# 24 of 128 expert score tiles are computed before the expert loop, which begins with turns that only use stored scores; modulation sums run from turn 30 on

### Which function is being tuned?

```python
def peer(h, wq, subkeys, u_tab, v_tab):           # 8 heads, 128 x 128 experts
    def one(xt):
        q = (xt @ wq).reshape(t, PEER_HEADS, 2, PEER_DKEY // 2)
        s1 = jnp.einsum('thd,nd->thn', q[:, :, 0], subkeys[0])
        s2 = jnp.einsum('thd,nd->thn', q[:, :, 1], subkeys[1])
        v1, i1 = lax.top_k(s1, PEER_TOPK)
        v2, i2 = lax.top_k(s2, PEER_TOPK)
        cand = v1[..., :, None] + v2[..., None, :]    # flattened to 256
        cidx = i1[..., :, None] * PEER_NKEYS + i2[..., None, :]
        sc, pos = lax.top_k(cand, PEER_TOPK)
        ids = jnp.take_along_axis(cidx, pos, axis=-1)
        g = jax.nn.softmax(sc, axis=-1)
        a = jax.nn.gelu(jnp.einsum('thkd,td->thk', u_tab[ids], xt))
        return jnp.einsum('thk,thkd->td', g * a, v_tab[ids])

def modulation(cond, w_mod_l, b_mod_l):           # six parts of 1024
    m = jax.nn.silu(cond) @ w_mod_l + b_mod_l
    return jnp.split(m[:, None, :], 6, axis=-1)
```

### What was edited?

Class `Scores` holds rings of `u` rows, the two parts, the score's PSUM tile and 32 stored activations. Eight tiles are scored beside the queries, seven beside the choice, nine beside the gates, and six at the entry of the loop. In turns 0 to 26 the loop makes no score; from turn 27 on it scores three turns ahead. The rings of query weights go from three to two. The two parts of the modulation that TensorE summed beside the choice become sums of VectorE in the loop: five parts, one step in two turns, from turn 30 on. All gates go through DRAM, in eight blocks of 32 tokens, and come back eight first keys at a time. In the diff below the parts with the memory layout are left out.

```diff
-KEY_STEPS = modulation_steps([(0, 5), (1, 5)])
-KEY_RING = RAW * UNIT // D
...
-EXPERT_STEPS = modulation_steps([(1, 3), (1, 4), (1, 2)])
+ROW_PARTS = [(0, 5), (1, 5), (1, 2)]
+COLUMN_PARTS = [(1, 3), (1, 4)]
+EXPERT_STEPS = modulation_steps([*ROW_PARTS, *COLUMN_PARTS])
...
+U_RING = 4
+ACTS = 32
+AHEAD = ACTS - 2
+LEAD = 3
+BESIDE_QUERIES = PH
+BESIDE_CHOICE = 7
+BESIDE_GATES = 9
+AFTER_KEYS = BESIDE_QUERIES + BESIDE_CHOICE
+AFTER_GATES = AFTER_KEYS + BESIDE_GATES
...
+class Scores:
+    def __init__(self, nc, ctx, b, a):
+        sb = lambda n, s, dt=F32: ctx.enter_context(sbuf(nc, n, s, dt))
+        self.b, self.a = b, a
...
+    def load(self, eng, those):
+        for e in those:
+            if e >= U_RING:
+                eng.wait_ge(self.low_made, e - U_RING + 1)
+            eng.dma_start(self.rows[:, e % U_RING, :], self.a["peer_u_turned"][e]).then_inc(self.row_in[e % U_RING], 16)
+    def high(self, act, e):
+        act.wait_ge(self.row_in[e % U_RING], 16 * (e // U_RING + 1))
+        if e >= 2:
+            act.wait_ge(self.scored, e - 1)
+        act.activation(self.hi[:, e % 2, :], self.rows[:, e % U_RING, :], ACT.Copy).then_inc(self.high_made, 1)
+    def low(self, eng, e):
+        eng.wait_ge(self.high_made, e + 1)
+        if e:
+            eng.wait_ge(self.low_made, e)
+        eng.tensor_tensor(self.lo[:, e % 2, :], self.rows[:, e % U_RING, :], self.hi[:, e % 2, :].bitcast(F32),
+                          ALU.subtract).then_inc(self.low_made, 1)
+    def score(self, pe, out, e):
+        b = self.b
+        pe.wait_ge(self.low_made, e + 1)
+        if e >= 2:
+            pe.wait_ge(self.kept, e - 1)
+        for k in range(KD):
+            c = slice(k * P, k * P + P)
+            last = product(pe, out, self.hi[:, e % 2, c], self.lo[:, e % 2, c],
+                           b.hhi[:, k, 0:TOK], b.hlo[:, k, 0:TOK], k == 0, k == KD - 1)
+        last.then_inc(self.scored, 1)
+    def keep(self, act, out, e, weighed=None):
+        act.wait_ge(self.scored, e + 1)
+        if e >= ACTS:
+            act.wait_ge(weighed, e - ACTS + 1)
+        act.activation(self.acts[:, e % ACTS, :], out, ACT.Gelu_apprx_tanh).then_inc(self.kept, 1)
...
                     pool.tensor_tensor(b.wlo[:, n % b.low_spl, :], b.wraw[:, n % RAW, :],
                                        b.whi[:, n % b.spl, :].bitcast(F32), ALU.subtract).then_inc(split, 1)
+                    u.low(pool, n - NORM_AHEAD)
+                for e in range(PH - NORM_AHEAD, BESIDE_QUERIES + 2):
+                    u.low(pool, e)
...
                 for g in range(G):
                     if g % 2 == 0 and NORM_AHEAD <= g // 2 + 1 < PH:
                         unit(g // 2 + 1)
+                    if g == 0:
+                        u.high(act, 0)
+                        u.high(act, 1)
...
+                    if g % 2:
+                        u.keep(act, pu[:, g // 2 % 2, 0:TOK], g // 2)
+                        u.high(act, g // 2 + 2)
+                for e in range(BESIDE_QUERIES, AFTER_KEYS):
+                    u.keep(act, pu[:, e % 2, 0:TOK], e)
+                    u.high(act, e + 2)
+                    if e == BESIDE_QUERIES:
+                        choice.exponentials(act, 0)
+                for n in range(1, choice.decisions):
                     choice.exponentials(act, n)
...
+                rows_left = list(range(BESIDE_QUERIES + 2, AFTER_KEYS + 2))
+                def next_low():
+                    if rows_left:
+                        u.low(dve, rows_left.pop(0))
+                dve.wait_ge(split, PH - NORM_AHEAD)
                 for n in range(choice.decisions):
-                    choice.decide(dve, b, link, n)
+                    choice.decide(dve, b, link, n, next_low)
                     choice.second_keys(dve, n)
+                    next_low()
                     if n:
                         choice.finish(dve, link, n - 1)
                 choice.finish(dve, link, choice.decisions - 1)
+                while rows_left:
+                    next_low()
...
-                score(G - 1)
-                pe.wait_ge(spread, 1)
-                pe.wait_ge(q_copied, G)
-                for n, (i, _, _, k) in enumerate(KEY_STEPS):
-                    pe.wait_ge(gate_in[n % KEY_RING], 16 * (n // KEY_RING + 1))
-                    for c in range(2):
-                        cs = slice(c * 512, c * 512 + 512)
-                        if k < KD:
-                            last = pe.matmul(sums[i][:, c, :], condition[:, k, :], rows[:, n % KEY_RING, cs],
-                                             start=(k == MOD_BLOCKS[0]), stop=(k == MOD_BLOCKS[-1]),
-                                             skip_group_check=True)
-                        else:
-                            last = pe.matmul(sums[i][:, c, :], b.ones[0:1, :], rows[0:1, n % KEY_RING, cs],
-                                             start=False, stop=False, skip_group_check=True)
-                    last.then_inc(gate_used, 1)
-                pe.wait_ge(gate_kept, 1)
+                    if g == G - 1:
+                        score(g)
+                    if g % 2:
+                        u.score(pe, pu[:, g // 2 % 2, 0:TOK], g // 2)
+                for e in range(BESIDE_QUERIES, AFTER_KEYS):
+                    u.score(pe, pu[:, e % 2, 0:TOK], e)
                 choice.turn(pe, b)
...
+V_RING = 4
+GATE_BLOCK = 32
+GATE_BLOCKS = TOK // GATE_BLOCK
+GATE_BUFFERS = 3
+CHUNK = 8
+CHUNKS = 2
...
+    after = [(7 * j + 6) | 1 for j in range(BESIDE_GATES)]
...
+                first_u = AFTER_KEYS + U_RING
+                u.load(sp, range(first_u, first_u + 2))
+                for e in range(V_RING):
+                    load_v(b, a, l, sp, e, v_in)
+                for block in range(GATE_BLOCKS):
+                    i = block % GATE_BUFFERS
+                    sp.wait_ge(stored, PER_BLOCK * (block + 1))
+                    sp.dma_start(b.gates[block], gate_buffer(b, i)).then_inc(gates_out[i], 16)
+                    if block:
+                        u.load(sp, [first_u + 1 + block])
...
+                    if g in after:
+                        e = AFTER_KEYS + after.index(g)
+                        u.score(pe, pu[:, e % 2, 0:TOK], e)
...
+                    block, place = divmod(pair, PER_BLOCK)
+                    i, n = block % GATE_BUFFERS, 2 * GROUP * place
                     act.wait_ge(summed, 2 * pair + 2)
+                    if place == 0 and block >= GATE_BUFFERS:
+                        act.wait_ge(gates_out[i], 16 * (block // GATE_BUFFERS))
                     src = ps[:, pair % PS].rearrange("p g (n i) -> p i (g n)", n=GROUP)
-                    for gm, first_key, end in kept_in[t]:
-                        last = act.activation(gm[:, :, n:n + 2 * GROUP], src[:, first_key:end, :], ACT.Copy)
-                    last.then_inc(stored, 1)
+                    act.activation(gate_buffer(b, i)[:, :, n:n + 2 * GROUP], src, ACT.Copy).then_inc(stored, 1)
                     for j, before in enumerate(first_by_act[:-R1A]):
                         if before // 2 == pair:
                             first_rows(j + R1A)
-                act.wait_ge(stored, PAIRS)
-                for q in range(4):
-                    act.wait_ge(gates_out[q], 16)
-                act.activation(gate_rows(b)[:, 1], gm1_first[:, 0:GATE_RING, :], ACT.Copy).then_inc(kept, 1)
+                    if 2 * pair + 1 in after:
+                        e = AFTER_KEYS + after.index(2 * pair + 1)
+                        u.keep(act, pu[:, e % 2, 0:TOK], e)
+                        u.high(act, e + 2)
...
+                    if g in after[1:]:
+                        u.low(dve, AFTER_KEYS + after.index(g) + 1)
+                u.low(dve, AFTER_GATES + 1)
...
+    turn_of = [AHEAD + 2 * n for n in range(len(EXPERT_STEPS))]
+    loads_ahead = 6
+    done_at = [turn_of[MOD_STEPS * (i + 1) - 1] + 2 for i in range(len(ROW_PARTS) + len(COLUMN_PARTS))]
+    spreads = {done_at[i] + c: (i, c) for i in range(len(ROW_PARTS)) for c in range(2)}
+    spread_turns = sorted(spreads)
+    columns_at = done_at[-1]
...
+                first_u = AFTER_GATES + U_RING
+                u.load(sp, range(first_u, first_u + 2))
+                for i in range(GATE_BUFFERS):
+                    sp.wait_ge(gates_out[i], gates_stored(i))
+                for chunk in range(CHUNKS):
+                    load_gates(b, sp, chunk, g_in)
+                u.load(sp, range(first_u + 2, AHEAD + 2 + U_RING))
...
+                def keep(e):
+                    u.keep(act, pu[:, e % 2, 0:TOK], e, weighed)
+                    if e + 2 < E:
+                        u.high(act, e + 2)
+                def turn(s):
+                    e = s + 1
+                    if AHEAD <= s + LEAD < E:
+                        keep(s + LEAD)
+                    if e < E:
+                        act.wait_ge(weighed, e + 1)
+                        if e >= 2:
```

(120 more changed lines are left out.)

222 lines of the change are left out of this document (71 added, 151 removed).

### What does the profiler show before the change?

How to read it: one execution, slowest core, us unless ns; L and a number is a source line. 1 busy time by engine, 2 the same in 40 slices (tenths; PEclk the granted TensorE clock), 3 DMA queues, 4 the chain that set the end, 5 groups by cost and what they waited for, 6 DMA issues and landing times. The chain is left out here.

```text
span 1895.2 us, 24408 instructions; the slowest of 8 cores (1858.9 to 1895.2 us)
## 1 busy us (share of the span) xinstructions
PE 1669.6 (88%) x8971; PEld 1354.8 (71%) x8971; DVE 1251.1 (66%) x2304; ACT 791.1 (42%) x1241; POOL 298.4 (16%) x275
## 2 busy tenths in 40 slices
PE   2789888988978899999999999999989988885776
PEld 2667667877937789999999999998978766663111
DVE  5665774675999755566666666665564657676865
ACT  1322644433208644444444444444443366451111
POOL 0240030003408400000000000000004120025662
PEclk7889978999989999999999999999999988766777
DMA  9775533762330797777777777765436436739995
GB/s 271 224 232 176 157 100 129 274 233 92 116 100 7 284 312 241 226 234 243 242 232 229 246 233 236 228 206 169 137 129 204 158 123 214 267 126 309 314 318 205
DMA packets 110432, 387.40 MB, mean 204 GB/s; under 512 B 18945, under 2 KB 30505, under 8 KB 96489
## 3 DMA queue, kind: packets, MB, share of 16 engines
q1 hardware_dynamic: 84089, 316.60, 50.9%
q0 software_dynamic: 15120, 55.06, 8.7%
q10 hardware_dynamic: 11104, 14.17, 2.8%
HBM read 368.80 MB, written 19.09 MB: 205 GB/s over the span
## 5 line engine op out<-in xcount | busy, mean ns | idle before, releaser
L221 PE MATMUL ps_act<-h_hi,u_hi 128*128 128x256 f32 x1024 | 292.5, 286 | 4.0 <-DVE u_lo L2720 4.0
L222 PE MATMUL ps_act<-h_lo,u_hi 128*128 128x256 f32 x1024 | 291.4, 285 | 0.0
L223 PE MATMUL ps_act<-h_hi,u_lo 128*128 128x256 f32 x1024 | 291.3, 284 | 0.0
L235 ACT ACTIVATE w_high<-w_raw 128x2048 fp32r<-128x2048 f32 x93 | 177.7, 1915 | 233.0 <-PE proj_acc L223 95.7
L245 DVE TENSOR_TENSOR w_low<-w_raw,w_high 128x2048 fp32r<-128x2048 f32 x90 | 210.3, 2347 | 92.5 <-ACT w_high L235 56.9
L221 PEld LDWEIGHTS ps_act<-h_hi,u_hi 128*128 128x128 f32 x1024 | 197.9, 193 | 9.8 <-DVE u_lo L2720 4.4
L222 PEld LDWEIGHTS ps_act<-h_lo,u_hi 128*128 128x128 f32 x1024 | 197.8, 193 | 5.6 <-issue 0.8
L2746 DVE TENSOR_TENSOR v_lo<-gates_tile,v_hi 128x1024 fp32r<-128x1024 f32 x128 | 156.8, 1225 | 68.1 <-ACT v_hi L2704 68.1
L221 PE MATMUL expert_acc<-v_hi,w_hi 128*128 128x512 f32 x512 | 200.9, 392 | 0.1
L222 PE MATMUL expert_acc<-v_lo,w_hi 128*128 128x512 f32 x512 | 200.7, 392 | 0.0
L223 PE MATMUL expert_acc<-v_hi,w_lo 128*128 128x512 f32 x512 | 199.2, 389 | 0.0
(11 more groups left out here) (414 smaller groups left out, 3261.8 us busy)
## 6 DMA issues: line engine op xcount, KB each, us to landing
w_raw<-w_in_units_in SPq DMA_DIRECT2D x64, 1024.0 KB, 7.7
gates_tile<-peer_u_turned_in SPq DMA_DIRECT2D x128, 512.0 KB, 5.2
gates_tile<-peer_v_in SPq DMA_DIRECT2D x128, 512.0 KB, 5.0
w_raw<-w_mod_in SPq DMA_DIRECT2D x24, 512.0 KB, 4.5
w_raw<-w_branch_units_in SPq DMA_DIRECT2D x12, 1024.0 KB, 6.4
gates_tile_later<-w_mod_in SPq DMA_DIRECT2D x24, 512.0 KB
gates_tile<-gate_scratch ACTq DMA_DIRECT2D x20, 512.0 KB, 6.6
proj<-w_mod_in SPq DMA_DIRECT2D x16, 512.0 KB, 9.0
```

The source lines that it names most:

```text
L221: pe.matmul(out, ah, bh, start=first, stop=False, skip_group_check=True)
L222: pe.matmul(out, ah, bl, start=False, stop=False, skip_group_check=True)
L223: return pe.matmul(out, al, bh, start=False, stop=last, skip_group_check=True)
L235: act.activation(b.whi[:, n % b.spl, :], b.wraw[:, raw, :], ACT.Copy).then_inc(high, 1)
```

### How fast was the old version?

| | before |
|---|---|
| median of three runs | 1890.05 us (1883.8 to 1909.0) |
| the profiled execution | 1896.82 us, span 1895.2 us on its slowest core (core 5) |
| spans of the eight cores | 1858.9 to 1895.2 us |
| PE busy over the span | 1669.6 us (88%) |
| DVE, ACT, POOL busy | 1251.1 us (66%), 791.1 us (42%), 298.4 us (16%) |
| first and last matmul of the score tiles | 661.6 and 1391.1 us |
| first and last matmul of the adding | 681.8 and 1399.6 us |
| loop, VectorE: product with gates, `w_lo`, `u_lo` and `v_lo` | 0.43, 0.43, 1.23, 1.23 us each |
| loop, ScalarE: gelu, `w_hi`, `u_hi`, `v_hi` | 0.38, 0.42, 1.05, 1.05 us each |
| query stage: top keys of the last group end on VectorE | 531.3 us; the last query matmul starts at 519.2 us |

### Did it help?

Change in run time: +0.96%.

The changed kernel takes 1909.41 us (median of ten runs, 1902.32 to 1930.95) against 1891.63 us for the kernel before in ten runs: a ratio of 1.0096, with a 95% interval of 1.0076 to 1.0116. It is 18 us slower; 1873 us was forecast. Runs in which the cores of one die had a lower clock than the others are left out of all comparisons. The profiled execution took 1905.37 us, with spans of 1881.9 to 1903.8 us.

What follows compares the result with a forecast made beforehand. The prediction took TensorE to bound the loop, never idle (717.85 of 718 us). Its terms were 1890 - 70 (after 657 us) + 31 (queries) + 9 (choice) + 14 (gates) = 1874 us; it predicted 1873 us, range 1842 to 1898.

Steps and rivals of the forecast that it cites:

- The loop's pace: Loop: a turn is 2.75 us of adding and 2.87 us of score tile; part after 657 us some 70 us shorter.
- The forecast's terms: After 657 us: 69 us of tiles removed, 5 us entry gain, 17 us tiles hidden, 13 us add-only loss, 4 us spreads.
- The entry of the loop: Before the first add: six further tiles (17 us) fill most of 25 us; last gate store and first load keep about 20.
- The add-only turns: Loop turns 0 to 26: the four-instruction chain takes 3.24 us against TensorE's 2.75 us, losing 13 us.
- The queries, the step that failed: Query stage with eight tiles: GpSimd's order slows pairs; top keys and sums end near 567, not 536, +31 us.
- VectorE's lag of 16 us: Query stage: VectorE's 16 us lag behind TensorE would absorb half of the eight tiles' 23 us cost.
- its five terms: Price of a query pair: 1.5 + 1.9 + 4.6 + 2.3 + 2.9, given as 13.4 us instead of 7.5.
- the cheap case: Query stage: it costs only TensorE's own 10 us, and the kernel takes 1850 us.
- The choice and the gates: Stages after the queries: seven splits add 9 us in VectorE's choice; nine splits and interleaving add 14 us beside the gates.
- The rival named for a slower end: Add-only turns lag DMA queues or lowered clock, GpSimd's splits stretch: 25 us more each, about 1925 us; no separate chance given.

### Why was the prediction wrong?

**The main cause.** Eight of the 24 tiles were put beside the queries, a stage in which TensorE was busy 97% of the time. They lengthened it by 49.5 us (until VectorE had the top keys) and shortened the loop by 19 us. With those eight tiles alone put back into the loop the kernel took 0.9946 of the time of the kernel before (0.9919 to 0.9973); with them it took 1.0096. The 49.5 us have two parts. TensorE's own time for the tiles, 23 us, was only moved from one stage that it bounds to another. The rest is waiting and its consequences: GpSimd splits a unit of query weights (4.6 us) ahead of the ready score row (2.35 us), so TensorE stands for 3.2 to 3.5 us in front of tiles, and ScalarE waits at the start for the first row to land. With both orders turned round, and nothing else, the stage shrank by 28 us to what the tiles themselves explain, and the kernel took 0.995 (0.9934 to 0.9967) of the time before.

**Where the forecast missed.** It was 36 us too low (1873 against 1909 us), and the stage lengths account for 33 of them: 20 in the queries, 15 in the entry and the loop together, less 2 in the choice and beside the gates.

**The loop's pace.** That a score tile is worth 2.87 us and an add 2.75 us to TensorE was right: a turn with both still takes 5.62 us. The part after the gates was to be 70 us shorter; it was 55 us shorter (loop -63.9, entry +8.6), so 15 us of the gain were missing. The forecast's terms (69 and 5 and 17 us gained, 13 and 4 us lost) add up to 74 and not to 70, and they count six tiles as newly hidden in the entry, where three had already been scored ahead of the first add before; with 9 us for the other three in place of 17 they give 66. The rest is the entry, and some 3 us that were not followed.

**The entry of the loop, mis-sized.** It was put at about 20 us, set by the last store and the first load of gates with six tiles hidden beside it. It took 33.6 us against 25.0 before. Program order set it, as far as the traces tell (no run changed this order): VectorE makes the low parts of all the entry's rows, at the pace of a tile each 2.9 us, before its first product with the gates, though the gates had landed 5 us earlier on one core of the changed kernel, and the first block 11 us earlier in the run described next. From the last gate matmul on that is seven tiles, not hidden but in line, and the second of them stands behind a wait of 3.09 us and takes 4.6 us at a granted clock of 0.64. With the score rows loaded ahead of the second block of gates the entry was still 31.1 us on all cores. This is 13 to 14 of the 36 us that the forecast missed.

**The add-only turns, mis-sized but harmless.** A turn of 3.24 us was forecast from the durations of its four instructions and their hand-overs. The low parts of the weights start 757.31 and 760.30 us into the span in two such turns, 2.99 us apart, because consecutive rows of one engine overlap: `v_hi` starts at 749.27 us, 0.32 us after `w_hi` at 748.95, whose row is 0.42 us long. The 13 us of loss were more nearly 27 x 0.24 = 6.5 us, an estimate from that spacing, so 6 us came back here.

**The queries, the step that failed.** The forecast named GpSimd's order and the chain behind it, put a pair of queries at 13.4 us instead of 7.5 (its five terms add up to 13.2), and let VectorE's lag of 16 us behind TensorE take in part of the delay: 8 x 5.9 = 47 us less 16 us is the 31 us that it gave the stage. It was 51 us. From the first to the last query matmul it was 54 us more (114.6 against 60.8), and the lag gave back under 3 us (12.7 us against 15.3). So 13 of the 20 us missed are the lag that was counted as slack, and 7 are the price of the pairs. The lag is VectorE's own work on the last groups. These are the windows behind the last query matmul on core 7, before and after (length, then busy us of TensorE, its weight loads, VectorE, ScalarE and GpSimd, granted clock, DMA share, GB/s):

```profile
515.90:531.50 15.60, 12.77 (x34) 6.04 (x33) 14.89 (x102) 1.67 (x2) 0.00 (x0) 0.89 0.28 79
...
561.30:573.90 12.60, 10.19 (x82) 9.59 (x80) 12.04 (x79) 4.33 (x6) 2.38 (x1) 1.00 0.21 66
```

VectorE is busy over 95% of both. With both orders turned round, too, the lag was 16.6 us and the stage 23 us longer than before, with nothing absorbed. So the cheap case that the forecast named as its upside, 10 us in this stage, was not there either.

In the price of the pairs, 2.9 us was taken for the tile, and on core 7 the five tiles behind a wait took 4.3 to 5.3 us, at a granted clock of 0.50 to 0.67; the one without a wait took 3.0 us at 1.00. The Trainium skill, "TensorE: Matmul & The Clock Gate", Part 1: The HAM clock gate, says that an idle array goes back to half of its 2.4 GHz; the traces agree (0.50 behind a wait of 3.53 us). With the wait filled by six constant matmuls all six tiles took 3.0 us, the first of them at a clock of 1.00, 10 us less in sum, and the stage became 6 us shorter; such a pair then took 13.3 us. Without the filling pairs took up to 15.7 us (474.13 to 489.79 us), and one with a sum of modulation columns in it 17 us. The first pair was another part, for which the forecast had no term: its tile ended 17.5 us after the first query matmul, because ScalarE waited for the landing of the first score row ahead of copying the first queries; with that turned round it was 13 us.

**The choice and the gates, right.** Seven low parts in the choice cost 8.5 us (9 forecast), nine tiles and low parts beside the gates 12.6 us (14 forecast). Both agree with a price of one low part on VectorE, 1.23 us each, and not with TensorE's 2.87 us a tile, which would be 20 and 26 us. No run took these tiles out by themselves.

**The rival named for a slower end, wrong.** Slow add-only turns and GpSimd's splits stretched by VectorE did not happen: those turns ran at a clock of 0.99 with TensorE's rows covering 65.43 of 66 us, and GpSimd's splits took 4.56 us, as before. The stretching went the other way: VectorE's 36 additions for the sums of keys took 20.2 us in the query stage instead of 6.3 (medians of the cores), and 6.4 us with the tiles taken out of the stage. Eight of these additions stretch on each core, and the traces show each beside an instruction of GpSimd. How much of the stage's end that costs no run shows. The Trainium skill, "GPSIMD Engine Reference", 4.1 Engine selection, puts a two-input operation on GpSimd at about twice VectorE's time; here it was 2.35 against 1.23 us for the score row, and so the order on GpSimd mattered.

### What carries over to other kernels?

Work on the bounding engine is saved by moving it only where that engine has idle time: look at its busy share in the target stage first. The time by which a following engine lags is slack only as far as that engine stands idle in it; here it was busy 14.89 of 15.60 us. In the target stage, price what the work adds on the engine that bounds it. Where a helper engine serves two consumers in a fixed order, let it make what is ready and needed first; here a wait in front of matmuls was paid a second time, by slower matmuls behind it. And when a prologue is merged into a loop, the first turn stands behind everything that program order puts ahead of it, however early its data arrive.

### What was not expected of the hardware?

- Behind waits of TensorE of 3.53 and 3.29 us the granted clock was 0.50 and 0.64 during the score tile, which took 5.3 and 4.5 us instead of 2.9; the one tile of the six with no wait ahead of it took 3.0 us.
- VectorE's additions for the sums of keys took up to 2.38 us instead of at most 0.23 us. On the eight cores 64 of the 288 in the query stage took over 0.4 us, and all 64 ran beside an instruction of GpSimd; none of the 176 that no such instruction overlapped did. These are two sets on core 7: GpSimd's splits and the additions beside them in the changed kernel, then the additions in the kernel before, with GpSimd idle.

```profile
542.83 4.57 POOL L1946 TENSOR_TENSOR w_low<-w_raw,w_high 128x2048 fp32r<-128x2048 f32 x1 [7.71 <-ACT w_high L1958]
547.36 4.89 POOL L1873 TENSOR_TENSOR u_lo<-u_rows,u_hi 128x1024 fp32r<-128x1024 f32 x2
545.92 6.50 DVE L1712 TENSOR_TENSOR sums<-best_keys 128x64 f32<-128x64 f32 x8
...
526.84 0.81 DVE L1712 TENSOR_TENSOR sums<-best_keys 128x64 f32<-128x64 f32 x8
```

- Constant 128x256 fp32 matmuls at full clock took 0.55 us each, as two rows, while one of the split products' matmuls takes 0.12 us. A filling has to be sized by its own rows.
